# Encoder block on 8 cores: the two column tiles of TensorE take the two halves of the output columns

## The diff under test

A unit's two column tiles no longer take even and odd contraction tiles of all columns; they take the lower and the upper half of the columns, each over all contraction tiles. So `piece` issues two matmuls per contraction tile, of half the width, both with the same stationary tile. The bank then holds finished sums, 64 tokens by half of the columns in `LOW` and the other half in `HIGH`. `unit_out` copies half as many columns (256, for `cq` 128), `unit_sb` is half as wide, and `combine` is a plain transpose of each 128x128 block, two per unit (one for `cq`), written so that `turned_bank` has its old layout. `pair_ident`, its input and its transfer go. A chunk's size and its place in the ring stay. The two chunks of an ffn2 unit are cut anew: each has half of the contraction tiles of gate and up side by side, as the other units' chunks have.

```diff
 def _block(tag, n):
-    _unit(f"{tag}{n}", [(0, 0, 4, 0, BANK, 0), (1, 4, 4, 0, BANK, 0)], [(4, BANK)] * 2, D_TILES)
+    _unit(f"{tag}{n}", [(0, 0, 4), (1, 4, 4)], [(4, BANK)] * 2, D_TILES)
...
 for _j in range(FF_PAIRS):
-    _unit(f"ffn2_{_j}", [(0, 0, D_TILES, 0, COLS, 0), (1, 0, D_TILES, COLS, COLS, 0)], [(D_TILES, COLS)] * 2, D_TILES)
+    _block("ffn2_", _j)
...
-        unit_sb = [at(f"unit_sb{b}", [P, BANK], SM + 11 + 2 * b) for b in range(2)]
+        unit_sb = [at(f"unit_sb{b}", [P, COLS], SM + 11 + b) for b in range(2)]
...
+        def unit_cols(u):
+
+            return (P if kind(u) == "cq" else COLS)
+
         def unit_bank(u):
-            return ps_b[:, u % 2, :]
+            return ps_b[:, u % 2, 0:unit_cols(u)]
...
-            sp.dma_start(pair_ident[:, :], pair_identity).then_inc(S["consts_loaded"], 16)
...
-                copy(unit_sb[u % 2][:, 0:cols], unit_bank(u)[:, 0:cols], scale).then_inc(S["unit_out"], 1)
+                copy(unit_sb[u % 2][:, 0:unit_cols(u)], unit_bank(u), scale).then_inc(S["unit_out"], 1)
...
-                    s = slice((before + k - k0) * width, (before + k - k0 + 1) * width)
-                    last = nc.tensor.matmul(unit_bank(u)[(LOW, HIGH)[k % 2], col0:col0 + width], stack[:, k, :],
-                                            raw[SLOT[c]][:, s], start=k < 2, stop=k >= k_tiles - 2)
+                    for half, rows in enumerate((LOW, HIGH)):
+                        first = (2 * (skipped + k - k0) + half) * cols
+                        last = nc.tensor.matmul(unit_bank(u)[rows, :], stack[:, k, :], raw[SLOT[c]][:, first:first + cols],
+                                                start=k == 0, stop=k == k_tiles - 1)
...
-                for i in range(2 if kind(u) == "cq" else 4):
-                    last = nc.tensor.matmul(turned_bank(u)[:, i * OWN:(i + 1) * OWN],
-                                            unit_sb[u % 2][:, i * P:(i + 1) * P], pair_ident[:, :],
-                                            start=True, stop=True)
+                n = unit_cols(u) // P
+                turned = turned_bank(u)[:, 0:2 * n * OWN].rearrange("p (h i t) -> p h i t", i=n, t=OWN)
+                for i in range(n):
+                    last = nc.tensor.transpose(turned[:, :, i, :], unit_sb[u % 2][:, i * P:(i + 1) * P], ident[:, :])
                 last.then_inc(S["turned"], 1)
```

More of the change, by code:

```diff
@@ L98 @@
 for _n in range(2):
-    _unit(f"yf{_n}", [(0, 0, GROUPS, 0, BANK, 0)], [(GROUPS, BANK)], GROUPS)
+    _unit(f"yf{_n}", [(0, 0, GROUPS)], [(GROUPS, BANK)], GROUPS)
 _wide("ya")
@@ L105 @@
 for _n in range(2):
-    UNITS.append((f"out{_n}", [(_first + 2 * _h + _n, 4 * _h, 4, 0, BANK, 0) for _h in range(2)], D_TILES))
+    UNITS.append((f"out{_n}", [(_first + 2 * _h + _n, 4 * _h, 4) for _h in range(2)], D_TILES))
 _chunks("ck1", (D_TILES, P))
-_unit("cq", [(0, 0, 4, 0, COLS, 0), (0, 4, 4, 0, COLS, 4)], [(D_TILES, COLS)], D_TILES)
+_unit("cq", [(0, 0, 4), (0, 4, 4)], [(D_TILES, COLS)], D_TILES)
 _chunks("cv", (D_TILES, COLS))
 for _n in range(2):
-    _unit(f"co{_n}", [(0, 0, 2, 0, BANK, 0)], [(2, BANK)], 2)
+    _unit(f"co{_n}", [(0, 0, 2)], [(2, BANK)], 2)
 for _j in range(FF_PAIRS):
-    _unit(f"ffn2_{_j}", [(0, 0, D_TILES, 0, COLS, 0), (1, 0, D_TILES, COLS, COLS, 0)], [(D_TILES, COLS)] * 2, D_TILES)
+    _block("ffn2_", _j)
 DOWN2_SPLIT = [[4, 4, 4, 4, 4, 2], [4, 4, 4, 4, 2, 2, 2]]
 for _n in range(2):
-    _unit(f"down2_{_n}", [(_i, sum(DOWN2_SPLIT[_n][:_i]), _k, 0, BANK, 0) for _i, _k in enumerate(DOWN2_SPLIT[_n])],
+    _unit(f"down2_{_n}", [(_i, sum(DOWN2_SPLIT[_n][:_i]), _k) for _i, _k in enumerate(DOWN2_SPLIT[_n])],
           [(_k, BANK) for _k in DOWN2_SPLIT[_n]], FF_TILES)
@@ L157, in encoder_block @@
 def encoder_block(nc, xT, memT, stream, gains, head_gains, rope, channel_dft, position_dft, identity,
-                  pair_identity, outT):
+                  outT):
     with ExitStack() as ctx:
@@ L176, in encoder_block @@
         head_ones = at("head_ones", [P, P], SM + 1)
-        pair_ident = at("pair_ident", [P, OWN], SM + 1.5)
         gain = at("gain", [P, 6, D_TILES], SM + 1.75)
@@ L618, in unit_out @@
             def unit_out(u):
-                cols = COLS if kind(u) == "cq" else BANK
                 act.wait_ge(S["chunk_used"], LAST_CHUNK[u] + 1)
@@ L930, in _ @@
             norm_half(0)
-            dve.wait_ge(S["consts_loaded"], 48)
+            dve.wait_ge(S["consts_loaded"], 32)
             nc.vector.tensor_scalar(head_gain[:, 2:3], head_gain[:, 1:2], SCALE, None, ALU.mult)\
@@ L1327, in piece @@
                 stack = UNIT_STACK[kind(u)]
-                c, k0, nk, col0, width, before = pieces[i]
+                c, k0, nk = pieces[i]
+                cols = unit_cols(u)
+                skipped = sum(n for other, _, n in pieces[:i] if other == c)
                 if i == 0 and u >= 2:
@@ L1333, in piece @@
                     for semaphore, value, at_k in ready:
-                        if k == at_k and col0 == 0:
+                        if k == at_k:
                             pe.wait_ge(S[semaphore], value)
-                    s = slice((before + k - k0) * width, (before + k - k0 + 1) * width)
-                    last = nc.tensor.matmul(unit_bank(u)[(LOW, HIGH)[k % 2], col0:col0 + width], stack[:, k, :],
-                                            raw[SLOT[c]][:, s], start=k < 2, stop=k >= k_tiles - 2)
+                    for half, rows in enumerate((LOW, HIGH)):
+                        first = (2 * (skipped + k - k0) + half) * cols
+                        last = nc.tensor.matmul(unit_bank(u)[rows, :], stack[:, k, :], raw[SLOT[c]][:, first:first + cols],
+                                                start=k == 0, stop=k == k_tiles - 1)
                 if i == len(pieces) - 1 or pieces[i + 1][0] != c:
@@ L1363, in _ @@
             pe.wait_ge(S["up_out"], FF_PAIRS)
-            pe.wait_ge(S["consts_loaded"], 48)
+            pe.wait_ge(S["consts_loaded"], 32)
             unit(U["q0"], [("x_own_made", 1, 0)])
@@ L1652, in weight_stream @@
                *column_chunks(a["w_cv"][0]), *column_chunks(a["w_co"][0], BANK),
-               *gate_up(a["w2_gate"][0], a["w2_up"][0], range(FF_PAIRS)),
+               *blocks(np.stack([a[f"w2_{n}"][0].reshape(D_MODEL, FF_PAIRS, COLS) for n in ("gate", "up")], axis=2)
+                       .reshape(D_MODEL, 2 * D_FF)),
                *[c for n, split in enumerate(DOWN2_SPLIT)
@@ L1699 @@
         "identity": np.eye(P, dtype=np.float32),
-        "pair_identity": np.concatenate([np.eye(OWN, dtype=np.float32)] * 2),
     }
@@ L1709 @@
     nc = _bacc.Bacc("TRN2", target_bir_lowering=False, num_devices=CORES)
-    order = ["xT", "memT", "stream", "gains", "head_gains", "rope", "channel_dft", "position_dft", "identity",
-             "pair_identity"]
+    order = ["xT", "memT", "stream", "gains", "head_gains", "rope", "channel_dft", "position_dft", "identity"]
     args = [nc.dram_tensor(name, in_maps[0][name].shape, F32, kind="ExternalInput").ap() for name in order]
```

## The computation

```python
h = h + 0.5 * swiglu(rmsnorm(h, g_ffn1), w1_gate, w1_up, w1_down)        # d_ff 2816
p = rmsnorm(h, g_mix) @ w_in                                             # q | k | v | fourier | gate_f | gate_a
y_f = fourier_mixer(f) @ w_fourier_branch                                # 4 groups of 128 channels
y_a = gqa_axial_attention(q, k, v, ...) @ w_attn_branch                  # 16 q heads, 4 kv heads, rotary
h = h + (sigmoid(gate_f) * y_f + sigmoid(gate_a) * y_a) @ w_out
h = h + memory_cross_attention(rmsnorm(h, g_cross), rmsnorm(mem, g_mem)) # 4 heads, 256 memory rows
h = h + 0.5 * swiglu(rmsnorm(h, g_ffn2), w2_gate, w2_up, w2_down)
out = rmsnorm(h, g_final)
```

## Where the time went without the edit

| | |
|---|---|
| median of 3 runs | 616.97 us (615.36 to 617.08) |
| the profiled execution's own time | 616.61 us |
| its span, slowest core (core 2) | 614.8 us |
| spans of the eight cores | 607.0 to 614.8 us |
| TensorE matmul busy | 584.5 us, 95% |
| VectorE, ScalarE, GpSimd busy | 255.8, 181.1, 60.4 us |
| read from HBM | 105.90 MB, 173 GB/s over the span |
| unit matmuls (L1337), the 256-column group | 51.9 us busy, x400 |

### Profiler output for the unedited kernel

One profiled execution on the slowest core, in us unless ns is written; L12 is line 12 of the kernel. 1 busy time (PEld: TensorE's weight loads), 2 busy tenths in 40 slices (PEclk: granted clock), 3 DMA queues, 4 the chain that ended last, 5 costly groups with the idle time before them and its releaser, 6 DMA issues.

```text
span 614.8 us, 7172 instructions; the slowest of 8 cores (607.0 to 614.8 us)
## 1 busy us (share of the span) xinstructions
PE 584.5 (95%) x3082; PEld 452.9 (74%) x3082; DVE 255.8 (42%) x283; ACT 181.1 (29%) x224; POOL 60.4 (10%) x47
## 2 busy tenths in 40 slices
PE   3899999999999999999999999996999998899996
PEld 2688888888888888888888888575895467766632
DVE  4863535254333224425336534588643223212201
ACT  3642313223112112313115323535534332300010
POOL 4100000000000000000000001098003800000000
PEclk9999999999999999999999999997999998899999
DMA  8951323122333321312113336983819999999993
GB/s 205 322 190 69 136 70 102 52 65 90 102 138 111 113 118 69 138 43 85 44 58 113 138 136 196 323 306 101 286 57 261 291 277 345 340 337 313 330 337 129
DMA packets 17888, 106.63 MB, mean 173 GB/s; under 512 B 2368, under 2 KB 2880, under 8 KB 7360
## 3 DMA queue, kind: packets, MB, share of 16 engines
q1 hardware_dynamic: 16992, 103.39, 51.9%
q10 hardware_dynamic: 864, 2.78, 1.5%
HBM read 105.90 MB, written 0.26 MB: 173 GB/s over the span
## 4 chain that ended last, share of the span: by engine, by line
PE 86%; DMA 6%; DVE 4%; ACT 1%; SPq 1%; issue 1%; DVEq 0%; ACTq 0%
PE ps_b L1337 13%; PE ps_a L354 9%; PE ps_a L356 9%; PE ps_a L355 9%; PE ps_b L354 7%; PE ps_b L356 7%; PE ps_b L355 6%; DMA raw<-stream 6%; PE ps_d L356 4%; PE ps_d L354 4%; PE ps_d L355 4%; PE ps_d L1357 3%; PE ps_c L356 3%; PE ps_c L354 3%; PE ps_c L355 3%; DVE w_lo L860 1%
## 5 line engine op out<-in xcount | busy, mean ns | idle before, releaser
L860 DVE TENSOR_TENSOR w_lo<-raw,w_hi 128x2048 fp32r<-128x2048 f32 (+4 forms) x48 | 92.2, 1930 | 12.7 <-ACT w_hi L529 12.7
L529 ACT ACTIVATE w_hi<-raw 128x2048 fp32r<-128x2048 f32 (+4 forms) x48 | 75.7, 1585 | 52.6 <-PE ps_d L356 24.5
L354 PE MATMUL ps_a<-x_hi,w_hi 128*128 128x512 f32 x192 | 76.3, 397 | 11.3 <-DVE x_lo L877 11.3
L355 PE MATMUL ps_a<-x_lo,w_hi 128*128 128x512 f32 x192 | 75.7, 394 | 0.0
L356 PE MATMUL ps_a<-x_hi,w_lo 128*128 128x512 f32 x192 | 75.5, 393 | 0.0
L354 PE MATMUL ps_b<-x_hi,w_hi 128*128 128x512 f32 x176 | 69.0, 392 | 0.5 <-DVE w_lo L860 0.5
L355 PE MATMUL ps_b<-x_lo,w_hi 128*128 128x512 f32 x176 | 68.5, 389 | 0.0
L356 PE MATMUL ps_b<-x_hi,w_lo 128*128 128x512 f32 x176 | 68.5, 389 | 0.0
L1337 PE MATMUL ps_b<-raw,scaled 128*64 128x256 f32 (+1 forms) x400 | 51.9, 409 | 0.0
L354 PEld LDWEIGHTS ps_a<-x_hi,w_hi 128*128 128x128 f32 x192 | 36.6, 191 | 19.5 <-issue 11.9
L860 DVE TENSOR_TENSOR up_t<-ps_b,row_factor 128x1024 f32<-128x1024 f32 x11 | 13.5, 1225 | 76.5 <-PE ps_b L356 76.5
(11 more groups left out here) (212 smaller groups left out, 960.7 us busy)
## 6 DMA issues: line engine op xcount, KB each, us to landing
raw<-stream SPq DMA_DIRECT2D x80, 1024.0 KB, 16.9
raw<-stream SPq DMA_DIRECT2D x8, 768.0 KB, 4.9
raw<-stream SPq DMA_DIRECT2D x8, 640.0 KB, 4.2
raw<-stream SPq DMA_DIRECT2D x8, 512.0 KB, 24.5
h<-xT SPq DMA_DIRECT2D x4, 512.0 KB, 10.8
raw<-stream SPq DMA_DIRECT2D x4, 256.0 KB, 9.2
mem_early<-memT ACTq DMA_DIRECT2D x1, 1024.0 KB, 19.9
mem<-memT ACTq DMA_DIRECT2D x1, 1024.0 KB, 10.6
```

The source lines that it names most:

```text
L354: nc.tensor.matmul(out, a[0], b[0], start=start, stop=False)
L355: nc.tensor.matmul(out, a[0], b[1], start=False, stop=False)
L529: return nc.scalar.activation(out, in_, ACT.Copy, scale=scale)
L860: return nc.vector.tensor_tensor(out, a, b, op)
```

## Forecast, written ahead of the run

TensorE, VectorE and GpSimd order bounds 386 to 459.5, the full transfer queue bounds 459.5 to 605.3, then a tail chain. 0.25 + 0.60 + 0.65 = 1.5 us off 617.0 gives 615.5 us; range 613.0 to 617.8.

## Measured

New time over old: 0.9969, so close to no change.

The changed kernel takes 615.12 us (median of 18 runs) beside 617.16 us for the kernel before (18 runs). The ratio is 0.9969, with an interval of 0.9957 to 0.9982: 1.9 us faster, between 1.1 and 2.7. The forecast was 615.5 us. The profiled execution after took 614.25 us; its slowest core is core 6. The ratios here leave out the runs in which the cores of a die had a lowered TensorE clock, and where all runs had it no ratio is given. Each ratio is against the kernel before on the same chip; on the chips of the experiments that kernel takes 613.6 to 614.0 us in the runs compared, and not 617.

What follows compares the result with a forecast made beforehand.

Steps and rivals of the forecast that it cites:

- Units and turns: On TensorE: a unit 0.02 us longer; each turn 0.67 us shorter behind a unit, 0.62 behind products.
- Rival E: Added weight loads stand bare, 2.2 us in each of q0, q1 and gf1: 620.2 us; chance 0.05.
- q0 and q1, taken at 0: Their turns end 1.29 us earlier, but GpSimd's mem_sq holds off VectorE's head_b, so none of it arrives.
- Rival A: VectorE isn't held off by GpSimd, so the 1.29 us of q0 and q1 arrive: 614.2 us; chance 0.18.
- gf0, taken at 0.25: Its turn ends 0.62 us earlier, but scores wait for q_lo: gain 0.25 us, bounds 0.2 and 0.62.
- gf1, taken at 0.60: Its turn lies between products on busy TensorE: 0.62 less 0.02 us, gain 0.60, bounds 0.3 and 0.62.
- The full queue, taken at its length: From 459.5 to 605.3 transfers are the bound; same bytes, same length (146 us), TensorE's savings there gain 0.
- Rival B: The queue's end doesn't follow its earlier start, so only the tail's 0.65 us remains: 616.3 us; chance 0.14.
- rival C: TensorE is the bound after all, so all 28 turns count, 18 us: 599 us; chance 0.04.
- Rival D: Idle TensorE in later ffn2 lowers its clock near the end, costing 1.7 to 4.5 us: 618.5 us; chance 0.09.
- wrong if the granted clock is below 1.00 in the last 50 us: Sign against the prediction: TensorE's granted clock below 1.00 in the last 50 us before the last landing.
- Tail, taken at 0.65: Behind the last chunk's landing, the last turn has six instructions fewer at 0.11 us: gain 0.65 us.

Runs made afterwards that it cites:

- without the squares: GpSimd's squares of the memory tokens and their three sums left out: kernel before 611.06 us (ratio 0.9948), changed kernel 608.47 us (0.9903).
- with them moved: Memory squares moved to ScalarE behind q1's eviction, sums to TensorE ahead of gf0: kernel before 610.47 us (ratio 0.9945), changed kernel 608.64 us (0.9916).
- half the bytes: Only the first half of each chunk from ffn2_0 on loaded and read twice: kernel before 614.28 us (ratio 1.0001), changed kernel 599.29 us (0.9772).
- the other 23 units in the new way: Kernel before with the new scheme in all units except q0, q1, gf0, gf1 and down2_1: 615.59 us, ratio 1.0031.
- the first place: Memory squares on ScalarE behind head_root, sums on TensorE behind gf0: kernel before 659.27 us, changed kernel 654.03 us, no ratio.
- the last kernel: Changed kernel with the memory squares moved to ScalarE behind q1's eviction and their sums to TensorE ahead of gf0: 608.64 us, ratio 0.9916.

## Afterwards

### Why the prediction was right, and where it was not

*Units and turns.* As worked out: 3.61 us against 3.60, turns 0.37 and 0.22 to 0.23 against 0.37 and 0.23. Rival E is out, but not by the prediction's argument. It added 32 loads of 140 ns to 4.48 us and found them longer than the unit. The loads of the two column tiles lie beside one another in the trace: the earlier trace rows has 400 loads of 140 ns, 56 us in sum, and 30.6 us busy. In a unit of core 6 after they cover 2.2 us, in one before 1.1, so E's price would have been 1.1 us for a unit and not 2.2. What puts E out is the time of the unit: 1.1 us more of loads, and 3.61 us in place of 3.58. The Trainium skill's rule on the row group (TensorE: Matmul & The Clock Gate, "The mechanism"), weighed in the prediction, does not hold here.

*q0 and q1, taken at 0.* The size is right: the mean distance from the square's start to `q_lo`'s end changed by 0.12 us, while without the squares 1.30 us arrive at `head_b` and 1.29 at `q_lo`. The mechanism is right in part. VectorE is held off beside GpSimd's work, as the prediction says. The Trainium skill (SBUF — State Buffer, "SBUF: two separate sides") describes VectorE and GpSimd as sharing one pair of ports under a lock that one instruction holds to its end; the 3.58 us of `head_b` beside a square, and its 1.22 us in all cores without one, agree with that. But a second wait, which the prediction left out, stands behind it: GpSimd's own order. Its rotation of the keys comes behind the square and the three sums. Core 2 of the kernel before:

```profile
402.57 6.30 POOL L421 TENSOR_TENSOR mem_sq<-mem_sq 128x1024 f32<-128x1024 f32 x3
408.82 2.39 POOL L421 TENSOR_TENSOR head_b<-head_a,rope_cos 128x1024 f32<-128x1024 f32 x1
```

`head_a`, which the rotation reads, was done at 406.90; the rotation starts 1.9 us later, without idle time, when the sums end. In core 6 after it is the same (403.84 + 3.32 = 407.16, and 409.08). In all 16 cores of the two kernels the rotation starts at the end of the sums, 0.6 to 1.9 us behind `head_a`, and from its start to `q_lo`'s end it is 20.1 to 20.2 us. So what fixes `q_lo` is the start of the square, the time of GpSimd's four operations, and these 20 us. The runs without the squares, or with them moved, take away the hold and the queue on GpSimd together, and don't say what either is worth alone. An estimate says that the hold of `head_b` was not needed for the 0 in core 2: with the 1.22 and 1.28 us that they take without the squares, `head_b` and `head_a` would have ended at 404.1, and GpSimd, whose four operations took 9.4 us or more in every trace, at 407.5 or later.

So Rival A fails in this kernel and holds in the one without squares, but its condition, no hold, would by this estimate not have been enough in core 2. One qualification: from the square's start to `q_lo`'s end it is 30.98 to 30.99 us in the three cores after in which it starts earliest, and 30.06 in core 6, where GpSimd's four operations took 10.0 us in place of 10.5 to 11.0.

*gf0, taken at 0.25.* This step failed. In the slowest core it brought 0, outside its bounds of 0.2 and 0.62. The first score starts 0.26 us behind `q_lo`'s end, before (428.95 to 429.21) and after:

```profile
429.44 0.47 PE L1457 MATMUL ps_c<-k_both,q_hi 128*128 128x512 f32 x1 [0.53 <-DVE q_lo L861]
```

427.01 + 2.17 = 429.18, and TensorE had been idle for 0.53 us by then. I read those 0.26 us before as TensorE's lateness, since the turn ended at the same moment. They are what the release itself takes, and no shorter turn removes them. Only in three cores before, in which TensorE was late by more than that (scores 0.65 to 1.09 us behind `q_lo`), was there something to gain. Over the eight cores that distance fell from 0.50 to 0.33 us on average.

*gf1, taken at 0.60.* From the first scores to the load behind `f1`: 30.34 us in all eight cores before, 29.70 or 29.71 in all eight after, so 0.64.

*The full queue, taken at its length.* The 146 us were those of one core. Over all cores the length is 142.9 us on average before and 141.8 after, within its own spread. Rival B, a gain of the tail alone (0.65 us), lies outside the measured interval of 1.1 to 2.7 us. TensorE waits for chunks from 560 on, as foretold. But rival C, TensorE as the bound, was nearer in the kernel before than the 4% that I gave it: with half the bytes that kernel is not measurably faster. I had read a full share of the transfers and a busy TensorE in the same slices and named one of them the bound; in the kernel before both nearly were. Its trace had shown it in core 3, whose queue was the shortest (137.8 us): the last chunk landed at 594.42, and TensorE worked on alone until 600.46.

```profile
594.40:600.50 6.10, 6.10 (x31) 1.85 (x27) 0.00 (x0) 0.00 (x0) 0.00 (x0) 1.00 0.00 0
```

(Core 3 of the kernel before: transfers 0.00, TensorE 6.10 of 6.10 us.) The span of that core was 608.9 us, so it did not set the time. What rival C had wrong is its price: with the turns shortened TensorE is not the bound, and the transfers leave 1.9 of 15 us.

*Rival D.* The clock did fall to 0.50 for 3.4 us between 568 and 595 in six of eight cores, and for 6.8 us in core 4. By the prediction's own list ("wrong if the granted clock is below 1.00 in the last 50 us") this sign came, and the time held all the same: core 6 has 2.98 of 3.40 us busy at 0.50 and then works through (8.05 of 8.20 us) until it stands level with the queue at the last landing. Core 4 does not quite:

```profile
588.80:595.60 6.80, 5.61 (x26) 3.01 (x28) 0.85 (x2) 0.42 (x1) 0.00 (x0) 0.50 0.98 400
```

Its last chunk landed at 601.15, its unit matmuls ran on to 602.89, and its tail is 9.67 us instead of 8.85. It was not the slowest core. So D is real as a mechanism, and its price was 0.8 us in one core of eight in this execution, not the 3 us that I gave it. It can be dearer. In the kernel with the other 23 units in the new way a low stretch fell on the last landing of core 1 (598.84), and that core's tail was 11.45 us in place of 9.51:

```profile
597.50:601.00 3.50, 3.34 (x8) 0.72 (x8) 0.00 (x0) 0.00 (x0) 0.00 (x0) 0.51 0.15 61
```

Of these 1.9 us 1.2 lie ahead of the end of the last unit, which came 2.37 us behind the landing in place of 1.12. The prediction gave 1.7 for such a stretch at the last chunks.

*Tail, taken at 0.65.* 9.49 before, 8.85 after in the slowest core: 0.64. (The prediction says at one place that 7 us of work follow the last transfer; it is these 9.5, with which it then counts.)

The sum was 1.5 us; without gf0's term it would have been 1.25, and the interval of what was measured (1.1 to 2.7) holds both. So the time alone does not tell the failed term from a right one; the traces do.

### What to carry to other kernels

A full transfer queue and a full TensorE in the same stretch are two bounds; halve one of them in an experiment before you price the other. An engine's saving arrives where its end releases something that is late, here at five turns of 28, and it can vanish there behind GpSimd. Two signs tell of that. A two-input operation of VectorE takes two or three times as long as its twins: it is held off. And an operation of GpSimd starts without idle time though its input was ready before: it stood in GpSimd's own order. Work taken off GpSimd needs a place whose results come before the waits that follow in each engine's order; at the first place VectorE waited for them, the second gave 3.4 us.

### What the hardware showed that I had not expected

- One square and three sums on GpSimd, which the chain that ended last names in neither kernel, cost the kernel before 3.4 us (0.9945 when they are moved): they hold VectorE's operations off, and the rotation waits behind them. How the 3.4 us divide between the two is not shown.
- A release from VectorE to TensorE takes 0.26 us from the end of the one operation to the start of the other, in the cores of both kernels where TensorE stood ready.
- A stretch at the lower clock can cost less than half of its length or nothing: 3.4 us at 0.50 in the score loop cost 1.5 us there, and the same 3.4 us ahead of the last landing cost core 6 nothing. Whether one falls on the score loop differs from core to core in one execution: in the last kernel TensorE had stood idle for 2.1 us ahead of the scores in all eight cores, and the stretch came in four. What decides it is not shown.
